# A two-layer decoder step on one core: page copies, weight products and key tokens moved within the slots of its attention stage

**Profile.** How to read it: one execution, slowest core, us unless ns; L and a number is a source line. 1 busy time by engine, 2 the same in 40 slices (tenths; PEclk the granted TensorE clock), 3 DMA queues, 4 the chain that set the end, 5 groups by cost and what they waited for, 6 DMA issues and landing times.

```text
span 3473.2 us, 52737 instructions
## 1 busy us (share of the span) xinstructions
PE 3091.1 (89%) x20253; PEld 2841.4 (82%) x20253; DVE 1555.0 (45%) x1887; ACT 864.9 (25%) x1491; POOL 939.3 (27%) x461
## 2 busy tenths in 40 slices
PE   6888897889999999988888888888698999999997
PEld 6787886779999999977666666666397999999996
DVE  3554644762332211353665656656565232221236
ACT  3232321141101100123444554544504100110102
POOL 3221211233343433332121121121033333333331
PEclk9887987899999999998998999998799999999999
DMA  3010110101111111113333233332311111111111
GB/s 103 26 30 25 36 36 15 36 25 49 42 42 49 43 42 49 36 30 92 92 98 104 87 116 93 97 110 80 98 37 31 48 39 46 48 43 43 48 34 59
DMA packets 311748, 195.99 MB, mean 56 GB/s; under 512 B 12842, under 2 KB 309495, under 8 KB 311610
## 3 DMA queue, kind: packets, MB, share of 16 engines
q1 hardware_dynamic: 302522, 189.63, 18.4%
q10 hardware_dynamic: 9088, 4.52, 0.4%
HBM read 178.70 MB, written 15.40 MB: 56 GB/s over the span
## 4 chain that ended last, share of the span: by engine, by line
issue 52%; PE 19%; POOL 16%; DVE 8%; ACT 4%; DMA 1%; POOLq 1%; SPq 0%; DVEq 0%; ACTq 0%
PE bank L1443 9%; POOL WH L563 9%; POOL WL L566 6%; DVE E L1215 3%; PE bank L1693 2%; PE bank L1669 2%; PE bank L1606 2%; PE bank L1681 1%; PE bank L1620 1%; DVE KTP L1236 1%; ACT WTK L764 1%; PE bank L1649 1%; ACT E L795 1%; ACT E L797 1%; DVE Z L1218 1%
## 5 line engine op out<-in xcount | busy, mean ns | idle before, releaser
L1443 PE MATMUL bank<-XH,WH 128*128 128x352 f32 x3264 | 1084.1, 332 | 46.9 <-POOL XL L612 22.9
L1443 PE MATMUL bank<-XH,WL 128*128 128x352 f32 x3264 | 1063.1, 326 | 0.0
L1443 PE MATMUL bank<-XL,WH 128*128 128x352 f32 x3264 | 1061.8, 325 | 0.0
L563 POOL TENSOR_TENSOR WH<-RAW,zero 128x1024 fp32r<-128x1024 f32 (+1 forms) x204 | 394.7, 1935 | 2392.7 <-PE bank L1443 2284.1
L1443 PEld LDWEIGHTS bank<-XH,WH 128*128 128x128 f32 x3264 | 628.0, 192 | 70.8 <-issue 54.4
L1443 PEld LDWEIGHTS bank<-XH,WL 128*128 128x128 f32 x3264 | 629.1, 193 | 0.0
L1443 PEld LDWEIGHTS bank<-XL,WH 128*128 128x128 f32 x3264 | 625.7, 192 | 0.0
L1443 PE MATMUL bank<-HH,WH 128*128 128x352 f32 x1440 | 474.9, 330 | 60.3 <-DVE HL L1384 32.3
L566 POOL TENSOR_TENSOR WL<-RAW,WH 128x1024 fp32r<-128x1024 f32 (+1 forms) x204 | 512.0, 2510 | 16.0
L1443 PE MATMUL bank<-HH,WL 128*128 128x352 f32 x1440 | 468.1, 325 | 0.0
L1443 PE MATMUL bank<-HL,WH 128*128 128x352 f32 x1440 | 467.6, 325 | 0.0
(11 more groups left out here) (275 smaller groups left out, 3153.8 us busy)
## 6 DMA issues: line engine op xcount, KB each, us to landing
PG<-in_cache_k_dram SPq DMA_DIRECT2D x256, 128.0 KB, 2.3
PG<-in_cache_v_dram SPq DMA_DIRECT2D x256, 128.0 KB, 2.3
RAW<-in_ffn_w_gate_dram SPq DMA_DIRECT2D x44, 512.0 KB, 3.8
RAW<-in_ffn_w_up_dram SPq DMA_DIRECT2D x44, 512.0 KB, 3.8
RAW<-in_ffn_w_down_dram SPq DMA_DIRECT2D x32, 512.0 KB, 4.0
RAW<-in_c_w_in_dram SPq DMA_DIRECT2D x28, 512.0 KB, 4.6
RAW<-in_ab_w_in_dram SPq DMA_DIRECT2D x24, 512.0 KB, 3.7
RAW<-in_ffn_w_down_dram SPq DMA_DIRECT2D x16, 384.0 KB, 3.3
```

Of the source, the lines that this page charges most:

```text
L563: nc.gpsimd.tensor_tensor(WH[slot][:, 0:kb, :], RAW[slot][:, 0:kb, :], zero[:].to_broadcast([P, kb, P]), ALU.add).then_inc(w_split, 1)
L1443: last = t.matmul(bank[:, 0:CW], w[slot][:, k, :], x[:, k, CH[c]], start=n == 0, stop=n == 3 * kb - 1)
```

**Old kernel.**

| what | us |
|---|---|
| three runs, median (lowest to highest) | 3476.64 (3475.76 to 3479.94) |
| the profiled execution: its own time | 3475.26 |
| the profiled execution: span from first to last instruction | 3473.2 |
| PE busy, share of the span | 3091.1, 89% |
| DVE, ACT, POOL busy | 1555.0, 864.9, 939.3 |

**Reference program.**

```python
def stick_breaking(q, k, v, bias, q_pos, k_pos):
    z = einsum('nqhd,nkhd->nhqk', q, k) * (C_HEAD_DIM ** -0.5) + bias[None, :, None, None]
    mask = (k_pos[None, :] < q_pos[:, None])[None, None]
    log_beta = jax.nn.log_sigmoid(z)
    log_1m = jnp.where(mask, jax.nn.log_sigmoid(-z), 0.0)
    rest = lax.cumsum(log_1m, axis=3, reverse=True) - log_1m
    w = jnp.where(mask, jnp.exp(log_beta + rest), 0.0)
    return jnp.einsum('nhqk,nkhd->nqhd', w, v)
```

**Modification.** It moves work inside the slots; the arithmetic and the number of instructions stay as they were.

- Page copies: the first of each slot goes from DVE to ACT, ahead of `log1p_exp`; on DVE `exponent` is cut into `suffix_sums` and `exponent`, with copies between the pieces.
- Products: in slots 1 to 8 each is cut into two halves of 12 matmuls, one ahead of `turn` and one behind it; in slot 0 the whole product stands ahead of the second part of the logits.
- ACT: the products' results and `weights_turned` trade places; value tokens of the new rows are copied between the two heads' `log1p_exp`; in the last pair the weights are copied there too.
- Query remainders (`q_rest`) stand ahead of the second head's subtraction; key tokens of the even pairs go from slot 1 to slot 0; the small S product uses bank 4.
- Start of the stage: POOL splits the next weight pair before it builds the last masks, PE turns that mask (CAPQ) in slot 0 of pair 0, and ACT and DVE no longer wait for all masks.

```diff
@@ POOL, start of the stage
+                split_pair("c", KD, 1, 2)
                 for q in range(2):
                     ... (affine_select on WTN, ten in all)
-                split_pair("c", KD, 1, 2)
@@ ACT
+                def page_copied(hp, s):
+                    n = NGROUP * hp + s
+                    act.wait_ge(kp_tr, n + 1)
+                    if n:
+                        act.wait_ge(kp_z, n)
+                    nc.scalar.activation(KTP[:].rearrange("p j t -> p (j t)"), banks[4][:], ACT.Copy).then_inc(kp_ev, 1)
...
+                        if p < NPOS and not odd:
+                            for i in range(K_SPOTS[p][0]):
+                                page_copied(hp, step + i)
+                            step += sum(K_SPOTS[p])
...
                         if p < NPOS:
-                            for h in range(2):
-                                log1p_exp(hp, p, h)
-                        for x in items:
-                            item(*x, banks[7])
+                            log1p_exp(hp, p, 0)
                         if p == 0:
                             value_tokens(hp, 2)
                             for b in range(3 * odd):
                                 sample_turned(hp, b)
-                        if p == 1:
+                        elif p < NPOS and WIDE[p] and hp == NPAIR - 1:
+                            weights_turned(hp, p - 1, 0)
+                        if p < NPOS:
+                            log1p_exp(hp, p, 1)
+                        if p == odd:
                             for b in range(3):
                                 key_tokens(hp, b)
+                        if p >= 1 and (p == NPOS or not WIDE[p] or hp < NPAIR - 1):
+                            weights_turned(hp, p - 1, 0)
                         if p >= 1:
-                            weights_turned(hp, p - 1, 0)
+                            for x in items:
+                                item(*x, banks[4 if x[0] == "S" else 7])
@@ DVE
                             logits_in(hp, p, 0)
-                            copies()
+                            for _ in range(next(spots, 0)):
+                                if next(steps) == NGROUP:
+                                    sample_in(d, 0)
                             if WIDE[p]:
                                 logits_in(hp, p, 1)
                             copies()
+                            suffix_sums(hp, p, 0)
+                            copies()
                             exponent(hp, p, 0)
                             copies()
+                            suffix_sums(hp, p, 1)
+                            copies()
+                            query_rests(hp, p)
                             exponent(hp, p, 1)
-                            copies()
-                            copies()
@@ PE
+                        if p == 0:
+                            value_tokens(hp, 1)
+                            next_products(items, 0, KD)
                         fill()
                         if p < NPOS and WIDE[p]:
                             logits(hp, p, 1)
...
-                        for x in items:
-                            freed(ITEMS[ITEMS.index(x) - 1])
-                            item(*x, banks[7])
+                        if p >= 1:
+                            next_products(items, 0, KD // 2)
                         if p == 0:
                             value_tokens(hp, 2)
...
-                        if p == 1:
+                        if p == odd:
                             for b in range(2):
                                 key_tokens(hp, b)
                         fill()
...
                         if p >= 1:
                             turn(hp, p - 1, 0)
+                            next_products(items, KD // 2, KD)
                         fill()
```

More of the change, by code:

```diff
@@ L1189, in q_rest, with query_rests @@
                                            in1=QH[:, CH[c]].bitcast(F32), op0=ALU.mult, op1=ALU.subtract).then_inc(q_lo, 1)
+                def query_rests(hp, p):
+                    for kind, c, _ in items_of(hp + 1, p) if hp + 1 < NPAIR else ():
+                        if kind == "Q":
+                            q_rest(hp + 1, c, banks[7])
                 def keys_low(hp):
@@ L1273, in pair @@
                                 sample_in(d, 2)
+                                sample_suffix_sums(d)
+                            query_rests(hp, p)
+                            if not odd:
                                 sample_exponent(d)
-                        for kind, c, _ in items_of(hp + 1, p) if hp + 1 < NPAIR else ():
-                            if kind == "Q":
-                                q_rest(hp + 1, c, banks[7])
                 keys_low(0)
@@ L1549, in attention_pe, with new_token_cap, item @@
                 pe.wait_ge(ln_cent, 6)
-                pe.wait_ge(at_pool, 14)
-                t.transpose(banks[4][:, 0:NS], WTN[:], ident[0:NS, 0:NS]).then_inc(cap_mm, 1)
+                def new_token_cap():
+                    pe.wait_ge(at_pool, 14)
+                    freed(ITEMS[9])
+                    t.transpose(banks[6][:, 0:NS], WTN[:], ident[0:NS, 0:NS]).then_inc(cap_mm, 1)
                 def freed(x):
                     pe.wait_ge(q_lo if x[0] == "Q" else c_free, FREED[x])
-                def item(kind, c, hp, bank):
+                def item(kind, c, hp, bank, k0=0, k1=KD):
                     n = C_TILE[kind, hp]
-                    if c == 0 or kind == "S" or kind == "Q" and c == 2:
+                    if k0 == 0 and (c == 0 or kind == "S" or kind == "Q" and c == 2):
                         pe.wait_ge(w_split, 2 * n + 5)
                     if kind != "S":
-                        product(n % 2, KD, c, XH, XL, bank)
+                        for k in range(k0, k1):
+                            for m, (w, x) in enumerate(((WH, XH), (WL, XH), (WH, XL))):
+                                last = t.matmul(bank[:, 0:CW], w[n % 2][:, k, :], x[:, k, CH[c]],
+                                                start=k == 0 and m == 0, stop=k == KD - 1 and m == 2)
+                        if k1 == KD:
+                            last.then_inc(d_mm, 1)
                         return
@@ L1688, in values @@
                         pe.wait_ge(po_ev, NPOS * hp + p)
+                    if part == 0 and hp + p == 0:
+                        pe.wait_ge(cap_ready, 1)
                     pe.wait_ge(t_ev, TURN[hp, p, part, 1] + 1)
@@ L1696, in values, with next_products @@
                                 last.then_inc(pv_mm, 1)
+                def next_products(items, k0, k1):
+                    for x in items:
+                        if x[0] == "S":
+                            if k0 == 0:
+                                item(*x, banks[4])
+                            continue
+                        if k0 == 0:
+                            freed([y for y in ITEMS[:ITEMS.index(x)] if y[0] != "S"][-1])
+                        item(*x, banks[7], k0, k1)
                 def pair(hp):
```

37 lines of the change are left out of this document (23 added, 14 removed).

**After the run.** Faster: a run takes 1.7% less time than it did.

The changed kernel takes 3416.93 us (median of 4 runs, 3410.95 to 3423.71), the kernel before on the same chip 3476.2: ratio 0.9828, 95% interval 0.9812 to 0.9845. The prediction was 3419. The profiled execution took 3423.71 (span 3421.6), 51.6 less than the one of before; it is the slowest of the four.

A forecast was written before the change was run, and what follows sets the result against it. PE, busy for 89% of the span, was taken to bound the kernel, through its waits and lowered clock. Terms 6.6 + 6.4 + 7.5 + 2 - 3 + 37 = 56.5 us off 3475.3 gave 3419, range 3362 to 3456.

The forecast's parts named there:

- The start: Start of the stage: PE's first product no longer waits for the last masks; 6.6 us gained.
- The waits of the even pairs: PE's waits in each even pair fall from 16.0 to 14.4 us; 6.4 us gained over four pairs.
- The ACT copy of slot 1: Even pairs, slot 1: PE waits 0.35 and 2.25 us, with ACT's page copy behind slot 0's last exponentials.
- The rival with ACT's page copy late: Slots 1, 3, 5, 7: ACT's page copy holds up PE and the kernel gets slower, 3493 if 5 us late; chance 0.07.
- The waits of the odd pairs: PE's waits in each odd pair fall from 16.0 to 13.5 us; 7.5 us gained over three pairs.
- the 4.05 before the third key turn: Odd pairs, slot 1: PE waits 4.05 us for ACT's key copy, made behind slot 0's last exponential.
- 13.9 from waits: Pairs 0 to 6: shorter PE waits, 6.4 us in the even pairs and 7.5 in the odd ones.
- 37 from the clock: Pairs 0 to 6: two thirds of the 55 us lost to PE's half clock comes back, 37 us.
- Mean clock 0.96 to 0.98: Pairs 0 to 6: PE's granted clock rises from 0.92 to 0.96 to 0.98.
- The halves: Split products in 7 pairs: restarts cost 0 to 5.6 us, taken as 3 us lost.
- The last pair: Weights copied between the two heads' exp and log come some 2 us earlier in three slots; 2 us gained in all.
- Against the change: DVE's subtraction and sum both meet a full POOL split: 26 us less gained, 3445; chance counted with the 0.15 for unchanged clock.

The follow-up runs named there:

- the second profile: Profile of the unchanged changed kernel from a second set of 5 runs; median 3418.59 us, ratio 0.9835 to the kernel before.
- the filled waits: Changed kernel plus products of no use keeping PE busy in two waits (slots 0 and 3) of pairs 1, 3 and 5; 3420.40 us, ratio 0.9835.

**Why the prediction came out.**

**The start** was right: 6.6 predicted, a wait of 17.87 down to 11.55 in the profile, 6.62 when undone; at pair 0 it came out as 6.5 and 4.3 in the two profiles.

**The waits of the even pairs** were right one by one, but for one: VNS 1.5 to 1.8 (2.0 in the text), key copies 0.9 to 1.1 (1.25), slot 2 within 0.3, slot 3 at 1.5 to 2.6 (2.8), slot 8 at 2.0 (2.25). The ACT copy of slot 1 gave 0 to 1.9 (2.25). The rival with ACT's page copy late fell: PE waits for that copy in no slot but slot 1, and moving the copy to DVE changed nothing.

**The waits of the odd pairs** were right, but for one: the 4.05 before the third key turn measured 0.5 to 0.9. With PE at full clock it was 3.69. My slots were worked out at full clock; in the changed kernel PE comes to that place at half clock, and so late that little is left to wait.

What made the odd pairs shorter is shown in part only. They took 319.5 us together and take 295.2 (296.9 in the second profile); undoing the halves gives back 7 to 8 of these 23 to 24. No run undoes the rest: the order of weights and products' results on ACT, the whole product in slot 0, and a table that the description of the change leaves out, `V_SPOTS`, by which the value pages of the odd pairs stand at other spots of their slots.

**The size that failed** is the split of the sum for pairs 0 to 6. I had 13.9 from waits and 37 from the clock, 47.9 with the halves taken off. Measured were 36 from waits and 18 from shorter work (35 and 24 in the second profile), 53.8 in all (59.3), and of the shorter work only some 13 are clock (21, with 74.4 us of work at half clock in the second profile). Mean clock 0.96 to 0.98 was wrong: 0.93 and 0.94.

The waits after were put at 98 us (4 x 14.4 + 3 x 13.5); the profile has 81. Of the 17 too many, about 10 are the third key turn of the odd pairs and 5 the ACT copy of slot 1. The waits before were put at 112 (7 x 16.0) and are 117, since the 16.0 of an even pair leave out its waits of half a microsecond and less, with which pair 4 has 17.1. That slow work and waits are one account is shown in two places: where another engine sets the end of a wait, slow work ahead of it is taken out of the wait. In pair 5 the filled waits show it (3.69 with PE at full clock, 0.5 to 0.9 at half), and in pair 4 the two profiles of the same program (2.5 less work, 1.6 more standing). I worked out the waits after at full clock and then added the clock as a term of its own, at two thirds of all that it could give. The two errors had opposite signs, and the total for these pairs came out 6 to 11 too low.

**The halves** had -3 for restarts. Undoing them costs some 10, since they also cover ACT's copies in the odd pairs; that cover I had booked with those pairs' waits.

**The last pair** had a gain of 2 and lost 4.5 to 5 in the two profiles of the changed kernel, 1.5 to 5 in all ten with its edits. The failing step is "2 us in all": the weights did bring 2 us in three slots, but the slots behind them took back all of it and 1.2 more. The copies that stand between the heads in slot 0 were put at nothing, and slots 0 and 1 are 2.5 longer with them; how much of that is the clock was not shown.

**The total.** The profiled execution has 6.5 from the start, 53.7 from pairs 0 to 6, 5.0 lost in the last pair and 3.6 lost outside the stage, where the programs are the same: 51.6. The sum had 56.5 and the median came within about 2 us of the forecast. That the waits would move and where they would stand was right; that the number is so close is luck, since too little in pairs 0 to 6 and too much in the last pair and outside the stage nearly cancel.

**Against the change** stood 26 us less, if both DVE instructions met a full split of POOL. That did not come. In slot 2 of pair 4 the subtraction beside POOL took 2.81 and the sum 3.57, as the earlier trace rows have 2.60 and 3.57. Over pairs 0 to 6 the 112 subtractions took 111.0 before and 104.4 after, the sums 167.0 and 165.3. The Trainium skill, SBUF — State Buffer, section "SBUF: two separate sides", says that VectorE with two SBUF inputs and a GpSimd instruction that reads SBUF exclude each other for a whole instruction. The trace agrees with that after the change too: in that slot POOL's two instructions end at 2076.44 and 2079.61, and the subtraction and the sum 0.95 and 1.88 later.

What stays open: some 15 us of the odd pairs' gain, which no run undoes; which of the two patterns of an even pair (112.6 or 114) a run gets; and the key tokens' 0 to 5 us.

**What to carry to other kernels.**

Find, for each wait, the engine that sets its end; if that end does not depend on PE, the time of PE's work ahead of it, and its clock, are worth nothing as long as PE gets there first, and what counts is what lies behind. Put small copies that hold a bank between the long instructions of the engine that makes them, not behind them: 23 of the 32 copies of an even pair, moved ahead of a subtraction or of a sum and a subtraction, were worth 30 us here. Count what copies between two long instructions of a chain push back: in the last pair three slots gained 2 us each and the slots behind them took back all of it and 1.2 us more.

**What was not expected of the hardware.**

The clock also fell with PE hardly idle. In slot 6 of pair 5 the windows of the changed kernel, before and after the fall, read:

```profile
2219.91:2225.34 5.43, 5.30 (x50) 4.34 (x49) 2.89 (x5) 2.76 (x6) 1.84 (x1) 1.00 0.38 122
2225.34:2228.75 3.41, 3.41 (x14) 3.34 (x13) 2.85 (x3) 0.49 (x1) 0.00 (x0) 0.50 1.01 281
```

PE was busy for 5.30 of the 5.43 us before, but 24 of its matmuls there are those of the small S product, 32 columns each, one every 0.11 us. In pair 1 of the same profile PE does the same work, and the clock does not fall:

```profile
1795.97:1801.40 5.43, 5.30 (x50) 4.34 (x49) 2.88 (x5) 2.76 (x6) 1.85 (x1) 1.00 0.38 108
1801.40:1804.81 3.41, 3.41 (x25) 3.39 (x25) 2.85 (x3) 1.64 (x5) 0.00 (x0) 1.00 0.96 277
```

So neither this work alone nor the DMA traffic beside it, which is nearly the same, makes the clock fall; what decides was not shown. The fall costs 1.6 us: slot 6 takes 12.5 us with it and 10.9 without.
